# One subtraction in two of the experts' output stage moved from VectorE to GpSimd, the picked rows' sums respaced, and the joint with the scores reordered

## The chip, the cores and the metric

The program runs on one core of one Trainium2 chip. The metric is the device time of one execution in microseconds (us), lower is better; the kernel before was run three times and its median is the figure to compare with. TensorE (PE), VectorE (DVE), ScalarE (ACT), GpSimd (POOL) and SyncE (SP, which only starts transfers) each run their own queue in order and wait on semaphores.

## What is computed

The reference is a block of attention, retention and a product-key expert layer, followed by two more layers. The change touches only the output of the expert layer (`peer`), whose 16,384 experts are pairs of 128 by 128 keys:

```python
u_sel = jnp.take(u_tab, idx, axis=0)
h = jnp.einsum('bthkd,btd->bthk', u_sel, xb)
a = (jax.nn.gelu(h.astype(jnp.float32)) * g).astype(xb.dtype)
return jnp.einsum('bthk,bthkd->btd', a, jnp.take(v_tab, idx, axis=0))
```

There are 256 tokens of 1,024 features; each token picks 16 experts in each of 8 heads.

## The kernel before, in words

The kernel does not gather for most tokens. It treats the expert layer as dense: the scores' stage multiplies every token with every row of `u` (128 tiles of 128 experts), puts gelu times gate into `table` (128 experts on the partitions, 128 tiles, 256 tokens), and the output stage multiplies `table` with every row of `v`, again in 128 tiles of 128 rows by 1,024 columns. A float32 product is made of parts: a value is split into a high part (a rounded copy, made on ScalarE) and a low part (the value less its high part, a subtraction).

The output stage handles tile t as follows.
- SyncE loads `rows_raw` (512 KB) into a ring of eight (`ROWS_RING`); tile t+8 may be loaded once TensorE has used tile t (`v_rounds`). From tile 72 on it also puts five weight units of 1 MB for the next stage between the rows.
- ScalarE makes `rows_hi` of tile t (L1893, a ring of two, so it waits until tile t-2 is used), then `a_hi` of tile t+2 (L1881) and a copy for the second token block (L1882).
- VectorE makes `a_lo` of tile t+1 (L2647: `table` less `a_hi`, 192 tokens wide) and then `rows_lo` of tile t (L2654, 1,024 wide).
- TensorE (`output`) does ten matmuls of 512 columns: L957 with `rows_hi` and `a_hi`, L961 and L963 with `a_lo`, L966 with `rows_lo`. In the last tile the four output places are finished one after the other, so L966 comes after two matmuls there.

64 tokens (`SPARSE`) are left out of the dense product and gathered after all: 64 indirect transfers (`fetch_rows`, L3126, issued by GpSimd) bring 128 picked rows of `v` each into `gathered`, a ring of three, and 64 sums (`selected_sum`, L2643 on VectorE) add them, each weighted by its activation, into `sparse_sum` in PSUM. The activations come from `kept_hidden` in DRAM by 64 more indirect transfers (`fetch_hidden`, L3119), in batches of 16. Two adds (L2662) bring `sparse_sum` into `X`.

The order is written out by hand. Sum n stands behind `rows_lo` of tile `SUM_TILE[n]` in VectorE's queue. GpSimd's queue runs over the same 128 tiles; `FETCH_TILE` and `rows_tile` say at which one it issues each transfer. The rows of sum n go into the ring place of sum n-3 and so wait for it (`sparse_used`). The joint between the stages is the code around the last two tiles of scores (tiles 126 and 127), whose chain is `hidden_lo_part` (ACT, L1829), `hidden_sum` (DVE, L2591), `hidden_gelu_of_sum` (ACT, L1836), `hidden_into_table` (POOL, L3094).

## Time and profile before

| | us |
|---|---|
| three runs, median (lowest, highest) | 1702.26 (1699.45, 1706.89) |
| the profiled execution's own time | 1702.0 |
| its span in the trace | 1700.2 |
| TensorE busy in the span | 1661.1 (98%) |
| VectorE, ScalarE, GpSimd busy | 1084.2, 959.3, 1119.6 |
| the output stage, first L957 to last L966 | 706.2 to 1016.1 |

The profile lists, for each stretch of the span, how long every engine was busy, the clock granted to TensorE (1.00 is the full 2.4 GHz, 0.50 the lower level of 1.2 GHz), and the share in which the 16 DMA engines were busy. A row of the timeline has its start and length in us, the engine, the line of the kernel, what is written and read, and in brackets the idle time of that engine just before and what ended it. The recorded length of an indirect transfer on GpSimd also holds time in which GpSimd's queue stood at the wait behind it.

### The profile page before, as it was taken

How to read it: one execution, taken by the hardware profiler on the slowest of the kernel's cores; microseconds unless marked ns; L12 is line 12 of the kernel's file. 1: busy time of each engine (PE TensorE's matmuls, PEld its weight loads, DVE VectorE, ACT ScalarE, POOL GpSimd, SP SyncE). 2: the span in 40 equal slices, each digit the busy share in tenths (PEclk: the TensorE clock that was granted, in tenths of full speed). 3: DMA queues.
4: the chain of work that ended last, by engine and by line, in shares of the span. 5: the costliest groups of instructions: out<-in, count | busy, mean ns of one | idle time of the engine just before them, and what ended most of it. 6: DMA issues, size and time to landing. Idle time of an engine off the chain costs nothing.

```text
span 1700.2 us, 32807 instructions
## 1 busy us (share of the span) xinstructions
PE 1661.1 (98%) x12070; PEld 1462.8 (86%) x12070; DVE 1084.2 (64%) x2040; ACT 959.3 (56%) x1542; POOL 1119.6 (66%) x506
## 2 busy tenths in 40 slices
PE   8999999999999999999999999999999999999998
PEld 6888889999999998878888778888888899888887
DVE  5324242997547676679999895455557975755555
ACT  5458553445544444556666557666567941356565
POOL 6965766788888888676665347666577451746563
PEclk9999999999999999999999999999999999999999
DMA  8544444566655555689999945465543412145552
GB/s 306 197 151 146 149 153 170 170 193 195 187 168 168 158 160 160 185 274 373 363 384 403 395 174 184 181 205 191 197 161 112 174 27 77 53 179 193 196 181 79
DMA packets 96002, 330.40 MB, mean 194 GB/s; under 512 B 32896, under 2 KB 33424, under 8 KB 78368
## 3 DMA queue, kind: packets, MB, share of 16 engines
q1 hardware_dynamic: 84448, 295.32, 51.6%
q0 software_dynamic: 11312, 33.68, 5.3%
q8 instruction: 65, 1.06, 0.3%
q14 instruction: 33, 0.27, 0.0%
q10 hardware_dynamic: 144, 0.07, 0.0%
HBM read 322.73 MB, written 5.24 MB: 193 GB/s over the span
## 4 chain that ended last, share of the span: by engine, by line
PE 74%; POOL 8%; issue 6%; DVE 5%; ACT 3%; DMA 3%; another core or an unknown queue 0%; POOLq 0%; DVEq 0%; ACTq 0%
PE bank L1086 8%; POOL rows_lo L3087 7%; PE bank L1107 7%; PE bank L894 7%; PE bank L966 5%; PE bank L1222 4%; PE bank L1090 4%; PE bank L900 4%; PE bank L637 4%; PE bank L643 4%; PE bank L638 4%; PE bank L926 2%; PE bank L957 2%; PE bank L963 2%; PE bank L961 2%
## 5 line engine op out<-in xcount | busy, mean ns | idle before, releaser
L3072 POOL TENSOR_TENSOR unit_lo<-unit_raw,unit_hi 128x2048 fp32r<-128x2048 f32 (+1 forms) x86 | 335.2, 3915 | 146.6 <-ACT unit_hi L1693 122.8
L3087 POOL TENSOR_TENSOR rows_lo<-rows_raw,rows_hi 128x1024 fp32r<-128x1024 f32 x128 | 309.2, 2417 | 73.1 <-ACT rows_hi L1813 46.0
L3162 POOL TENSOR_TENSOR up_lo<-up_raw,up_hi 128x2048 fp32r<-128x2048 f32 x22 | 111.3, 5058 | 156.3 <-ACT up_hi L1970 126.7
L1893 ACT ACTIVATE rows_hi<-rows_raw 128x1024 fp32r<-128x1024 f32 x128 | 135.8, 1061 | 113.6 <-PE bank L966 92.5
L2654 DVE TENSOR_TENSOR rows_lo<-rows_raw,rows_hi 128x1024 fp32r<-128x1024 f32 x128 | 161.8, 1264 | 23.8 <-ACT rows_hi L1893 20.7
L1693 ACT ACTIVATE unit_hi<-unit_raw 128x2048 fp32r<-128x2048 f32 x70 | 134.0, 1919 | 65.5 <-PE bank L643 36.8
L1086 PE MATMUL bank<-x_lo_hi,up_hi 128*128 128x512 f32 x640 | 159.8, 392 | 0.0
L900 PE MATMUL bank<-x_lo_hi,rows_lo 128*128 128x256 f32 x1024 | 143.3, 283 | 0.5 <-POOL rows_lo L3087 0.5
L900 PEld LDWEIGHTS bank<-x_lo_hi,rows_lo 128*128 128x128 f32 x1024 | 135.7, 190 | 6.4 <-POOL rows_lo L3087 0.9
L3126 POOL DMA_INDIRECT gathered<-in_v,picked_row x64 | 86.3, 1348 | 82.6 <-DVE bank L2643 53.1
L1086 PEld LDWEIGHTS bank<-x_lo_hi,up_hi 128*128 128x128 f32 x640 | 116.2, 189 | 21.6
L894 PE MATMUL bank<-x_lo_hi,rows_hi 128*128 128x512 f32 x512 | 132.5, 400 | 0.0
L896 PE MATMUL bank<-x_lo_hi,rows_hi 128*128 128x256 f32 x512 | 125.9, 283 | 0.0
L897 PE MATMUL bank<-x_lo_hi,rows_hi 128*128 128x256 f32 x512 | 125.6, 283 | 0.0
L1813 ACT ACTIVATE rows_hi<-rows_raw 128x1024 fp32r<-128x1024 f32 x64 | 67.7, 1059 | 84.2 <-PE bank L900 84.0
L1985 ACT ACTIVATE acc<-bank,param 128x256 f32<-128x256 f32 x88 | 49.7, 565 | 102.3 <-DVE bank L2760 102.3
L3166 POOL TENSOR_TENSOR down_lo<-down_raw,down_hi 128x2048 fp32r<-128x2048 f32 x22 | 101.6, 4619 | 8.4 <-ACT down_hi L1974 8.4
L894 PEld LDWEIGHTS bank<-x_lo_hi,rows_hi 128*128 128x128 f32 x512 | 91.6, 189 | 16.5
L896 PEld LDWEIGHTS bank<-x_lo_hi,rows_hi 128*128 128x128 f32 x512 | 98.3, 192 | 0.1
L897 PEld LDWEIGHTS bank<-x_lo_hi,rows_hi 128*128 128x128 f32 x512 | 98.3, 192 | 0.0
L3119 POOL DMA_INDIRECT stat<-kept_hidden,picked_place x64 | 76.8, 1200 | 32.0 <-issue 21.5
L1090 PEld LDWEIGHTS bank<-x_lo_hi,up_lo 128*128 128x128 f32 x640 | 87.3, 190 | 6.3
(513 smaller groups left out, 4235.3 us busy)
## 6 DMA issues: line engine op xcount, KB each, us to landing
...
rows_raw<-in_u SPq DMA_DIRECT2D x128, 512.0 KB
rows_raw<-in_v SPq DMA_DIRECT2D x128, 512.0 KB
...
```

The costliest lines, as they stand in the source:

```text
L894: mm(o[:, :], hi[:, k, :], x_both(k), start=k == 0, stop=False, skip_group_check=True)
L896: mm(o[:, SEQ:], hi[:, k, :], xu_hi[:, k, :], start=k == 0, stop=False)
L897: mm(o[:, SEQ:], hi[:, k, :], x_lo[:, k, :], start=False, stop=False)
L900: m = mm(o[:, SEQ:], lo[:, k, :], xu_hi[:, k, :], start=False, stop=k == KT - 1, skip_group_check=wide)
L1086: mm(o[:, :], tile(up_hi, k), x_both(k), start=k == 0, stop=False, skip_group_check=True)
L1090: t = mm(o[:, SEQ:], tile(lo, k), xf_hi[:, k, :], start=False, stop=k == KT - 1, skip_group_check=True)
L1107: t = mm(PS[4 + 2 * c + b][:, :], h[s][:, m, c * P:(c + 1) * P], w[s][:, m, b * 512:(b + 1) * 512], start=first and part == 0 and m == 0, ...
L1693: A(hi_tile(h)[:, :], unit_raw[SLOT_OF[n]][:, :], ACT.Copy).then_inc(S("unit_hi_ready"), 1)
L1893: A(rows_hi[q % 2][:, :], rows_raw[q][:, :], ACT.Copy).then_inc(S("v_hi_ready"), 1)
L2654: V.tensor_tensor(rows_lo[q][:, :], rows_raw[q][:, :], rows_hi_f[q % 2], ALU.subtract).then_inc(S("v_lo_ready"), 1)
L3072: return nc.gpsimd.tensor_tensor(unit_lo[SLOT_OF[n]][:, w], unit_raw[SLOT_OF[n]][:, w], hi, ALU.subtract)
L3087: nc.gpsimd.tensor_tensor(rows_lo[q][:, :], rows_raw[q][:, :], rows_hi_f[q % 2], ALU.subtract).then_inc(S("u_lo_ready"), 1)
```

## The change

1. The low parts of the activations (`a_lo`) of odd tiles are made by GpSimd, two tiles ahead, and those of even tiles by VectorE. TensorE waits on a semaphore for each parity. GpSimd's queue no longer waits for `v_hi_ready` at every tile; what paces it is `a_hi_ready` of tile t+2 at odd t.
2. The sums start at tile 22 and not 20, and are spread over 100 tiles and not 103, so the last is at tile 120 and not 121. The first batch of activations is fetched over 11 tiles and not 13. The rows of sum n are fetched at the tile of sum n-3 and not one later.
3. The two adds of `sparse_sum` into `X` stand at tiles 121 and 123 and no longer both in front of `rows_lo` of the last tile.
4. At the joint, ScalarE makes `rows_hi` and `a_hi` of the first output tiles before it finishes the last two tiles of scores; VectorE and GpSimd follow.

Two semaphores of later stages (`vv_ms`, `ys_ms`) become one, with the same waits.

```diff
-    SUM_TILE = [20 + n * 103 // PICKED for n in range(PICKED)]
-    FETCH_TILE = [4 + n * 13 // BATCH for n in range(BATCH)] + [SUM_TILE[n - n % BATCH - BATCH] + n % BATCH * 20 // BATCH for n in range(BATCH, PICKED)]
+    SUM_TILE = [22 + n * 100 // PICKED for n in range(PICKED)]
+    FETCH_TILE = [4 + n * 11 // BATCH for n in range(BATCH)] + [SUM_TILE[n - n % BATCH - BATCH] + n % BATCH * 20 // BATCH for n in range(BATCH, PICKED)]
...
-            def output(t, q, places=whole_tile, first=False, last=False):
+            def output(i, q, places=whole_tile, first=False, last=False):
+                t = i * ROWS_RING + q
...
-                pe.wait_ge(S("a_lo_ready"), t + 1)
+                pe.wait_ge(S("a_lo_odd_ready" if q % 2 else "a_lo_even_ready"), i * (ROWS_RING // 2) + (q // 2 + 1))
...
             with act.Fori(HALF_ROUND + 1, N_KEYS // ROWS_RING) as i:
                 half_round(i)
-            hidden_lo_part(N_KEYS - 2, ROWS_RING - 2)
-            hidden_gelu_of_sum(N_KEYS - 2, ROWS_RING - 2)
...
                         act.wait_ge(S("gates_applied"), GROUPS)
-                        for n in range(AHEAD):
-                            activations_hi(n, n)
+                        activations_hi(0, 0)
+                        hidden_lo_part(N_KEYS - 2, ROWS_RING - 2)
+                        activations_hi(1, 1)
+                        continue
+                    if first and q == 1:
+                        hidden_gelu_of_sum(N_KEYS - 2, ROWS_RING - 2)
                         hidden_lo_part(N_KEYS - 1, ROWS_RING - 1)
+                        activations_hi(2, 2)
                         hidden_gelu_of_sum(N_KEYS - 1, ROWS_RING - 1)
...
-                    if not (first and q == 0):
+                    if not (first and q == 0) and not (last and q == ROWS_RING - 1):
                         hidden_sum(n - 1, (q - 1) % ROWS_RING)
...
-            if upto >= 4:
-                ve.wait_ge(S("a_hi_ready"), 1)
-                V.tensor_tensor(a_lo[0][:, 0:DENSE], table[:, 0, 0:DENSE], a_hi_f[0], ALU.subtract).then_inc(S("a_lo_ready"), 1)
-            hidden_sum(N_KEYS - HALF_TILES - 1, ROWS_RING - 1)
...
+            activations_lo(0)
             for t in range(N_KEYS):
                 q = t % ROWS_RING
-                if t + 1 < N_KEYS:
+                if t % 2 and t + 1 < N_KEYS:
                     activations_lo(t + 1)
                 ve.wait_ge(S("v_hi_ready"), t + 1)
                 V.tensor_tensor(rows_lo[q][:, :], rows_raw[q][:, :], rows_hi_f[q % 2], ALU.subtract).then_inc(S("v_lo_ready"), 1)
+                if t == 0:
+                    for m in (2, 1):
+                        hidden_sum(N_KEYS - HALF_TILES - m, ROWS_RING - m)
                 for n in range(PICKED):
                     if SUM_TILE[n] == t:
                         selected_sum(n)
-                if t == N_KEYS - 2:
-                    for part in range(PARTS):
+                for part in range(PARTS):
+                    if t == SUM_TILE[-1] + 1 + 2 * part:
                         ve.wait_ge(S("sparse_used"), PICKED + part)
                         x = X[P - SPARSE:P, 1, :]
                         V.tensor_tensor(x, sparse_sum[part * SPARSE:(part + 1) * SPARSE, :], x, ALU.add).then_inc(S("sparse_used"), 1)
...
-            hidden_into_table(N_KEYS - HALF_TILES - 2, GROUPS)
...
-            rows_tile = [SUM_TILE[0] - 6] * GATHER_RING + [t + 1 for t in SUM_TILE[0:PICKED - GATHER_RING]]
-            hidden_into_table(N_KEYS - HALF_TILES - 1, GROUPS)
+            rows_tile = [SUM_TILE[0] - 6] * GATHER_RING + SUM_TILE[0:PICKED - GATHER_RING]
+            def activations_lo(t):
+                g.wait_ge(S("a_hi_ready"), 2 * t + 1)
+                nc.gpsimd.tensor_tensor(a_lo[t % A_RING][:, 0:DENSE], table[:, t, 0:DENSE], a_hi_f[t % A_RING], ALU.subtract).then_inc(S("a_lo_odd_ready"), 1)
+
+            activations_lo(1)
+            for m in (2, 1):
+                hidden_into_table(N_KEYS - HALF_TILES - m, GROUPS)
             for t in range(N_KEYS):
-                g.wait_ge(S("v_hi_ready"), t + 1)
+                if t % 2 and t + AHEAD < N_KEYS:
+                    activations_lo(t + AHEAD)
```

The order of the instructions shows three places. First ScalarE at the joint, before the change; `hidden_act` and `hidden_lo` belong to scores 126 and 127, `rows_hi` and `a_hi` to the output:

```order
L1829 ACTIVATE hidden_lo_124<-bank 128x256 [waits hidden_filled]
L1836 ACTIVATE hidden_act_125<-bank 128x256 [waits hidden_in_table,hidden_added]
L1893 ACTIVATE rows_hi0_118<-rows_raw0_102 128x1024 [waits hidden_filled,u0_loaded]
L1881 ACTIVATE a_hi0_130<-table_99 128x192 [waits gates_applied]
L1882 ACTIVATE a_lo0_134<-table_99 128x64
L1881 ACTIVATE a_hi1_131<-table_99 128x192
L1882 ACTIVATE a_lo1_135<-table_99 128x64
L1829 ACTIVATE hidden_lo_124<-bank 128x256 [waits hidden_filled]
L1836 ACTIVATE hidden_act_125<-bank 128x256 [waits hidden_in_table,hidden_added]
L1881 ACTIVATE a_hi2_132<-table_99 128x192
```

and after it:

```order
L1893 ACTIVATE rows_hi0_118<-rows_raw0_102 128x1024 [waits hidden_filled,u0_loaded]
L1881 ACTIVATE a_hi0_130<-table_99 128x192 [waits gates_applied]
L1882 ACTIVATE a_lo0_134<-table_99 128x64
L1831 ACTIVATE hidden_lo_124<-bank 128x256 [waits hidden_filled]
L1881 ACTIVATE a_hi1_131<-table_99 128x192
L1882 ACTIVATE a_lo1_135<-table_99 128x64
L1893 ACTIVATE rows_hi1_119<-rows_raw1_103 128x1024 [waits hidden_filled,u1_loaded]
L1838 ACTIVATE hidden_act_125<-bank 128x256 [waits hidden_in_table,hidden_added]
L1831 ACTIVATE hidden_lo_124<-bank 128x256 [waits hidden_filled]
L1881 ACTIVATE a_hi2_132<-table_99 128x192
L1882 ACTIVATE a_lo2_136<-table_99 128x64
L1838 ACTIVATE hidden_act_125<-bank 128x256 [waits hidden_in_table,hidden_added]
```

`rows_hi0` is now first and both steps of tile 126 stand behind it; `rows_hi1` has moved ahead of three steps.

VectorE over the last tiles, before (`X` with `bank` are the adds of `sparse_sum`):

```order
L2654 TENSOR_TENSOR rows_lo4_114<-rows_raw4_106,rows_hi0_118 128x1024 [waits v_hi_ready]
L2647 TENSOR_TENSOR a_lo2_136<-table_99,a_hi2_132 128x192 [waits a_hi_ready]
L2654 TENSOR_TENSOR rows_lo5_115<-rows_raw5_107,rows_hi1_119 128x1024 [waits v_hi_ready]
L2647 TENSOR_TENSOR a_lo3_137<-table_99,a_hi3_133 128x192 [waits a_hi_ready]
L2654 TENSOR_TENSOR rows_lo6_116<-rows_raw6_108,rows_hi0_118 128x1024 [waits v_hi_ready]
L2662 TENSOR_TENSOR X_52<-bank,X_52 64x1024 [waits sparse_used] x2
L2654 TENSOR_TENSOR rows_lo7_117<-rows_raw7_109,rows_hi1_119 128x1024 [waits v_hi_ready]
L2669 TENSOR_TENSOR X_52<-bank,X_52 128x512 [waits first_rows_summed] x2
```

and after:

```order
L2656 TENSOR_TENSOR rows_lo1_111<-rows_raw1_103,rows_hi1_119 128x1024 [waits v_hi_ready]
L2667 TENSOR_TENSOR X_52<-bank,X_52 64x1024 [waits sparse_used]
L2656 TENSOR_TENSOR rows_lo2_112<-rows_raw2_104,rows_hi0_118 128x1024 [waits v_hi_ready]
L2648 TENSOR_TENSOR a_lo0_134<-table_99,a_hi0_130 128x192 [waits a_hi_ready]
L2656 TENSOR_TENSOR rows_lo3_113<-rows_raw3_105,rows_hi1_119 128x1024 [waits v_hi_ready]
L2667 TENSOR_TENSOR X_52<-bank,X_52 64x1024 [waits sparse_used]
L2656 TENSOR_TENSOR rows_lo4_114<-rows_raw4_106,rows_hi0_118 128x1024 [waits v_hi_ready]
L2648 TENSOR_TENSOR a_lo2_136<-table_99,a_hi2_132 128x192 [waits a_hi_ready]
L2656 TENSOR_TENSOR rows_lo5_115<-rows_raw5_107,rows_hi1_119 128x1024 [waits v_hi_ready]
L2656 TENSOR_TENSOR rows_lo6_116<-rows_raw6_108,rows_hi0_118 128x1024 [waits v_hi_ready]
L2656 TENSOR_TENSOR rows_lo7_117<-rows_raw7_109,rows_hi1_119 128x1024 [waits v_hi_ready]
L2674 TENSOR_TENSOR X_52<-bank,X_52 128x512 [waits first_rows_summed] x2
```

The adds stand behind `rows_lo1` and `rows_lo3` of the last ring, and nothing is left in front of `rows_lo7`; only every second tile has an `a_lo`.

GpSimd from the first batch's end on, before (`stat` is an activation fetch, `gathered` a row fetch):

```order
L3119 DMA stat_56<-kept_hidden,picked_place_101 128x1
L3119 DMA stat_56<-kept_hidden,picked_place_101 128x1 [waits v_hi_ready] x2
L3119 DMA stat_56<-kept_hidden,picked_place_101 128x1 [waits v_hi_ready,hidden_gathered]
L3126 DMA gathered0_121<-in_v,picked_row_100 128x1024 [waits sparse_used,v_hi_ready]
L3119 DMA stat_56<-kept_hidden,picked_place_101 128x1
L3126 DMA gathered1_122<-in_v,picked_row_100 128x1024 [waits sparse_used,v_hi_ready]
L3119 DMA stat_56<-kept_hidden,picked_place_101 128x1
L3119 DMA stat_56<-kept_hidden,picked_place_101 128x1 [waits v_hi_ready]
L3126 DMA gathered2_123<-in_v,picked_row_100 128x1024 [waits sparse_used,v_hi_ready]
L3126 DMA gathered0_121<-in_v,picked_row_100 128x1024 [waits sparse_used,v_hi_ready]
```

and after:

```order
L3130 DMA gathered2_123<-in_v,picked_row_100 128x1024
L3136 TENSOR_TENSOR a_lo3_137<-table_99,a_hi3_133 128x192 [waits a_hi_ready]
L3136 TENSOR_TENSOR a_lo1_135<-table_99,a_hi1_131 128x192 [waits a_hi_ready]
L3136 TENSOR_TENSOR a_lo3_137<-table_99,a_hi3_133 128x192 [waits a_hi_ready]
L3130 DMA gathered0_121<-in_v,picked_row_100 128x1024 [waits sparse_used]
L3123 DMA stat_56<-kept_hidden,picked_place_101 128x1 [waits hidden_gathered]
L3136 TENSOR_TENSOR a_lo1_135<-table_99,a_hi1_131 128x192 [waits a_hi_ready]
L3130 DMA gathered1_122<-in_v,picked_row_100 128x1024 [waits sparse_used]
L3123 DMA stat_56<-kept_hidden,picked_place_101 128x1 x2
L3136 TENSOR_TENSOR a_lo3_137<-table_99,a_hi3_133 128x192 [waits a_hi_ready]
L3130 DMA gathered2_123<-in_v,picked_row_100 128x1024 [waits sparse_used]
L3123 DMA stat_56<-kept_hidden,picked_place_101 128x1
```

The subtractions stand between the fetches, row fetches wait for the sum alone, and the batch that was still being issued behind the first three row fetches is now complete before them.

## Rows read from the trace of the kernel before

**Rows 1.** The page: busy us, share of the span and instructions by engine

```profile
PE 1661.1 (98%) x12070; PEld 1462.8 (86%) x12070; DVE 1084.2 (64%) x2040; ACT 959.3 (56%) x1542; POOL 1119.6 (66%) x506
```

**Rows 2.** Windows of the output stage: length, busy us by engine, clock, DMA share, GB/s

```profile
706.20:757.00 50.80, 49.52 (x216) 40.39 (x216) 33.92 (x47) 33.35 (x72) 30.71 (x21) 1.00 0.83 259
757.00:872.00 115.00, 112.67 (x494) 92.62 (x495) 110.46 (x135) 71.44 (x147) 75.63 (x64) 1.00 0.97 361
872.00:986.00 114.00, 108.52 (x465) 87.44 (x464) 101.92 (x125) 69.37 (x140) 57.32 (x45) 0.99 1.02 398
986.00:1016.10 30.10, 27.02 (x109) 19.86 (x108) 28.51 (x27) 16.32 (x29) 13.73 (x9) 0.97 0.30 108
```

**Rows 3.** Timeline of TensorE, the places where it waited, and two tile starts

```profile
706.23 0.70 PE L957 MATMUL bank<-rows_hi,a_hi 128*128 128x512 f32 x2 [0.97 <-ACT a_lo L1882]
708.67 0.73 PE L966 MATMUL bank<-rows_lo,a_hi 128*128 128x512 f32 x2 [0.81 <-DVE rows_lo L2654]
709.70 0.62 PE L957 MATMUL bank<-rows_hi,a_hi 128*128 128x512 f32 x2
711.97 0.62 PE L957 MATMUL bank<-rows_hi,a_hi 128*128 128x512 f32 x2
...
758.47 0.73 PE L966 MATMUL bank<-rows_lo,a_hi 128*128 128x512 f32 x2 [1.91 <-DVE rows_lo L2654]
...
942.94 1.22 PE L966 MATMUL bank<-rows_lo,a_hi 128*128 128x512 f32 x2 [3.44 <-DVE rows_lo L2654]
...
1013.21 0.50 PE L966 MATMUL bank<-rows_lo,a_hi 128*128 128x512 f32 x1 [2.12 <-DVE rows_lo L2654]
```

**Rows 4.** Waits of the stage: who waited for whom, us, times, longest

```profile
POOL gathered L3126 <- DVE bank L2643: 53.1, 25, 4.6
...
DVE bank L2643 <- DMA gathered<-in_v,picked_row: 7.1, 5, 3.3
```

**Rows 5.** VectorE's three operations of the stage: ns minimum/median/maximum, first and last start

```profile
L2647 DVE TENSOR_TENSOR a_lo<-table,a_hi x127: 343/350/1446, 707.1 to 1006.8; 128x192 fp32r<-128x192 f32 x127
L2654 DVE TENSOR_TENSOR rows_lo<-rows_raw,rows_hi x128: 1208/1219/2315, 707.4 to 1011.9; 128x1024 fp32r<-128x1024 f32 x128
L2643 DVE SCALAR_TENSOR_TENSOR bank<-gathered,stat,bank x63: 1272/1281/1290, 758.3 to 996.7; 128x1024 f32<-128x1024 f32 x63
```

**Rows 6.** GpSimd's groups, 700 to 1012: count, busy us, mean ns

```profile
L3094 POOL TENSOR_TENSOR table<-hidden_act,table 128x256 f32 x2 | 1.5, 740 | 0.0
```

**Rows 7.** Chain of waits in the late gathers: start, us, what

```profile
879.26 8.12 DMA gathered<-in_v,picked_row
...
927.83 3.19 issue
```

**Rows 8.** Timeline of GpSimd: three fetches in a row, and a later one

```profile
794.25 1.09 POOL L3126 DMA_INDIRECT gathered<-in_v,picked_row  x1 [0.30 <-issue]
795.65 0.94 POOL L3119 DMA_INDIRECT stat<-kept_hidden,picked_place  x1 [0.30 <-issue]
796.90 1.09 POOL L3126 DMA_INDIRECT gathered<-in_v,picked_row  x1 [0.30 <-issue]
...
860.74 1.41 POOL L3126 DMA_INDIRECT gathered<-in_v,picked_row  x1 [3.07 <-DVE bank L2643]
```

**Rows 9.** Timeline of VectorE: the sum that used the transfer issued at 860.74

```profile
868.06 1.28 DVE L2643 SCALAR_TENSOR_TENSOR bank<-gathered,stat,bank 128x1024 f32<-128x1024 f32 x1
```

**Rows 10.** Timeline of VectorE over the last three tiles

```profile
1004.56 2.31 DVE L2654 TENSOR_TENSOR rows_lo<-rows_raw,rows_hi 128x1024 fp32r<-128x1024 f32 x1
...
1009.42 2.48 DVE L2662 TENSOR_TENSOR X<-bank,X 64x1024 f32<-64x1024 f32 x2
1011.93 1.23 DVE L2654 TENSOR_TENSOR rows_lo<-rows_raw,rows_hi 128x1024 fp32r<-128x1024 f32 x1
```

**Rows 11.** Timeline of GpSimd over the last tiles

```profile
1009.37 1.30 POOL L3072 TENSOR_TENSOR unit_lo<-unit_raw,unit_hi 128x512 fp32r<-128x512 f32 x1 [1.07 <-ACT rows_hi L1893]
```

**Rows 12.** Timeline of ScalarE at the joint

```profile
704.64 1.05 ACT L1893 ACTIVATE rows_hi<-rows_raw 128x1024 fp32r<-128x1024 f32 x1
```

20 lines of the change are left out of this document (10 added, 10 removed).

## The prediction

> **What bounds the kernel now.** I read the page first. TensorE is busy for 98% of the span [rows 1], so time can only come from places where it waits. The change touches one stage, so I turn to the windows of that stage. A tile takes 711.97 - 709.70 = 2.27 us from L957 to L957 when nothing is late [rows 3], and 128 tiles would take 290.2. The stage takes 1016.1 - 706.2 = 309.9, so 19.7 us are lost there, and this is all that the change can win. The windows say where. At ten matmuls a tile, the second stretch (115.0 us, x494) would need 112.0 and loses 3.0; the third (114.0 us, x465) would need 105.4 and loses 8.6; the last (30.1 us, x109) would need 24.7 and loses 5.4; the first loses the other 1.8, and 0.97 stands in front of it [rows 2, 3].
>
> Next comes the timeline of TensorE, for what ends each wait. Nearly always it is `rows_lo` L2654 on VectorE [rows 3]. VectorE is busy for 110.5 of 115.0 us in the second stretch [rows 2], and yet TensorE runs at full pace there, so VectorE is nearly but not quite the bound. What makes it late is in the waits: 7.1 us in five waits for a picked row's transfer [rows 4]. They all lie in the third stretch, where the DMA engines are busy for 1.02 of the time at 398 GB/s, against 0.97 at 361 before [rows 2]. A gather takes 8.12 us from its issue there [rows 7]. In the second stretch one issued at 860.74 was used at 868.06 with no idle before the sum, so it took at most 7.3 [rows 8, 9].
>
> **The change part by part.** Durations come from the profiled execution, whose own time is 1702.0, 0.3 below the median of 1702.26. I sum against 1702.0.
>
> *The joint.* ScalarE's `rows_hi` of tile 0 is at 704.64 because two steps of tile 126 stand before it [rows 12]. It then makes both `a_hi`, and TensorE waits 0.97 for them; `rows_lo` of tile 0 follows late and costs another 0.81 of idle, so that tile 0 took 3.47 = 709.70 - 706.23 and lost 1.20 [rows 3]. Now `rows_hi` comes first, some 2 us earlier, and both waits go: 2.2 us. What is late next is tile 1: its `rows_lo` stands behind both `hidden_sum` on VectorE and may meet GpSimd's `hidden_into_table` (0.74 [rows 6]). I charge 0.6 for that (at least nothing, at most two such meetings, 1.5). Sum **-1.6** (-2.2 to -0.7).
>
> *The first batch.* The idle 1.91 at 758.47 [rows 3] is VectorE standing at the activations of the first sums: the last of the batch were issued behind the first three row fetches. With the new table the batch is out by tile 14 and needed at tile 22, eight tiles (18 us) later, and nothing else is late there. TensorE lost 2.5 us in tiles 21 and 22 (the idle, a slow restart and a catch-up). **-2.5** (-2.5 to -1.9).
>
> *The end.* The two adds take 2.48 and stand in front of the last `rows_lo`, for which TensorE waits 2.12 [rows 3, 10]. After the move they lie behind `rows_lo` of tiles 121 and 123, where VectorE has 0.3 to 1 us a tile free: 2.1 to win, and what follows the stage moves up with it. Against this, `rows_lo` in these tiles takes 2.31 instead of 1.22 [rows 5, 10], because GpSimd's `unit_lo` pieces (1.30 alone [rows 11]) hold it up; one piece delays it by 1.1. The pieces stay, and three or four `a_lo` of about 0.6 are now added on GpSimd, while VectorE saves 0.27 for each (its start-to-start). That is 0.3 each and some of the adds' length, together 0.6. **-1.5** (-2.3 to -0.5).
>
> *The sums' spacing.* This has a price. Gather n can only start when sum n-3 is done, so what counts is the distance from `SUM_TILE[n-3]` to `SUM_TILE[n]`, four or five tiles. Four tiles are 9.07 us. In the busy stretch a sum (1.28 [rows 5]), the answer of GpSimd (about 0.8) and the transfer (8.12 [rows 7]) make 10.2, so a distance of four is 1.1 short. By the table of before, eleven distances are of four tiles, and those after tile 72 end at tiles 77, 85, 98, 106 and 114; the five waits of VectorE [rows 4] are at four of these and at 108. By the new table there are twenty, ten of them after tile 72, ending at 76, 79, 82, 90, 93, 101, 104, 107, 115 and 118. But where two overlap, the first wait lengthens the second distance, which leaves six: 76, 82, 90, 101, 107 and 115. The third stretch loses 8.6 now, and 3.19 of this is one late start of GpSimd at 927.83 [rows 7], with nothing waited for that the profile shows; it led to the idle of 3.44 and a slow restart (1.22 for the next pair instead of 0.73 [rows 3]), together some 5. I take six waits at 0.9 and no such late start, 5.4, plus 0.7 because the gathers are denser (0.64 and not 0.62 a tile) on engines that are full: 6.1 instead of 8.6. **-2.5** (-7 with every wait absorbed by VectorE's new slack, +1.4 with ten waits at 1.0).
>
> *VectorE's and GpSimd's load.* Over five tiles (11.33 us) VectorE has five `rows_lo` at about 1.15 from start to start, five `a_lo` at 0.27 and 3.1 sums at 1.2: 10.8. It now loses 2.5 `a_lo` and gains 0.1 sum: 10.2. GpSimd has, in the 20 of 25 tiles in which activations are fetched, four of these at 1.25 and 3.2 row fetches at 1.40 (795.65 to 796.90, 794.25 to 795.65 [rows 8]): 9.5 of 11.33. It gains 2.5 subtractions. GpSimd at 192 columns has no row; `hidden_into_table` at 256 takes 0.74 [rows 6] and `unit_lo` at 512 takes 1.30 [rows 11], so 0.0022 a column and 0.6 for 192. With a mean wait of 0.35 for VectorE's `rows_lo` to end, 2.4: 11.9 of 11.33, late by 0.6 per five tiles. A low part is needed 5.6 us after it could be made, so that does not reach TensorE, but the row fetches behind it start later, and in the second stretch the four-tile distances have little to spare (9.07 against 1.28 + 0.8 + at most 7.3 = 9.4). Ten such distances at 0.1: **+1.0** (0 to +12, see the rivals). The extra register instruction in TensorE's loop is costed at nothing, hidden by 2.27 us of matmuls queued ahead; uncovered it would be some 0.05 for half of 128 tiles, 3.
>
> Sum: -1.6 - 2.5 - 1.5 - 2.5 + 1.0 = -7.1, so **1702.0 - 7.1 = 1694.9, given as 1695**.
>
> **A rule of the Trainium skill against the rows.** The rows show that the two engines keep each other out: `rows_lo` 2.31 and not 1.22 beside a `unit_lo` piece [rows 5, 10]. SBUF — State Buffer, section "Who interferes with whom", in the Trainium skill has it that VectorE with two inputs in SBUF and a GpSimd instruction that reads SBUF exclude each other for the whole instruction, while a VectorE instruction with one such input does not contend. By that rule the trace agrees at the end of the stage, the sums (other input in PSUM) are free, and it speaks against this change; what it gives here is the second rival.
>
> **The rivals.**
> - *The gathers stop holding VectorE (0.25).* For it: VectorE gains 0.6 per five tiles, row fetches no longer wait for `v_hi_ready`, and GpSimd waits 53.1 us for VectorE's sums [rows 4], so has time. Against it: the DMA engines are at 1.02 [rows 2] and cannot answer faster. The third stretch would fall from 8.6 to about 2 and the second pay nothing: -1.6 - 2.5 - 1.5 - 6.6 = -12.2, 1690.
> - *The subtractions on GpSimd take VectorE's time (0.12).* Each of the 63 would hold up a `rows_lo` by its whole 0.6: five tiles cost VectorE 10.2 + 1.5 = 11.7, over 11.33 by 0.4, and 20 such groups lose 7. Against it: `a_hi` of tile t+2 is ready just after `rows_lo` of tile t has started, so mostly GpSimd waits and then runs beside a sum or VectorE's idle time. 1694.9 + 7 = 1702.
> - *GpSimd's queue becomes late (0.13; the one on the other side).* Place: tiles 22 to 40, 47 to 65 and 72 to 90. If each subtraction waits a whole `rows_lo` (1.2) and not 0.35, five tiles cost 9.5 + 2.5 x 1.8 = 14.0, late by 2.7; even half of it, 1.3, over the twelve groups of these stretches is 16 us, which comes back in part in the five tiles between, and each late fetch makes VectorE stand at its sum. About 13 lost: 1708, and 1715 with all. It decides from a mean wait of about 0.8 on.
>
> **How the numbers follow.** The forecast has 0.5, its own range being 1691 to 1699 (the ends of the terms, not all at once). The rivals have 0.25, 0.12 and 0.13. 0.5% is 8.5 us, about what a measurement of this kernel can tell from no change, so faster means below 1693.8: the first rival and a bit over a quarter of the forecast, 0.40. Slower, above 1710.8, is under half of the last rival, 0.06. The rest is 0.54. For the range I leave out one in ten on each side: 1686 to 1705.
>
> **What would show it.** Start of the first output matmul within 0.2 us of the last one of the scores, and tile 0 in 2.3. No wait for activations at tile 22. Idle before L966 in the last tile below 0.5. Waits of VectorE for gathered rows: about six in the third stretch, each near 1 us, and their total near 6. `a_lo` on GpSimd 0.6 alone and 1 on the mean; GpSimd's answer to a sum still near 0.8. The forecast is wrong if these waits spread to tiles before 72, if a wait for `a_lo` shows on TensorE, or if the third stretch keeps its late start on GpSimd.

## The result: slower, and the profile after

The changed kernel takes **1708.65 us** (median of 14 runs, 1705.21 to 1715.41), the kernel before 1701.78 in the same sessions (14 runs, 1699.17 to 1707.73). The ratio is 1.0041 with an interval of 1.0028 to 1.0053: 7.0 us slower, where 7.1 faster was forecast. The spans of the two profiled executions differ by as much, 1707.3 against 1700.2. In what follows a loss of a tile is its time beyond 2.27, the time of a tile in which nothing is late [rows 3].

The page of the changed kernel, busy time by engine, to be laid beside [rows 1]:

```profile
PE 1664.7 (98%) x12070; PEld 1459.9 (86%) x12070; DVE 1073.0 (63%) x1976; ACT 959.1 (56%) x1542; POOL 1181.9 (69%) x570
```

VectorE has 64 instructions less and only 11 us less work; GpSimd has 64 more and 62 us more work, nearly 1 us for each. TensorE's instructions are the same ones. Now the windows of the output stage of the changed kernel, cut at the starts of tiles 22, 72 and 116; the columns are those of [rows 2]:

```profile
704.90:758.60 53.70, 51.07 (x222) 41.02 (x221) 32.77 (x36) 33.32 (x71) 41.96 (x33) 1.00 0.78 245
758.60:883.30 124.70, 118.08 (x502) 92.53 (x500) 109.70 (x110) 72.98 (x150) 100.69 (x89) 1.00 0.95 340
883.30:990.90 107.60, 102.85 (x441) 81.44 (x440) 94.56 (x98) 65.84 (x133) 79.17 (x67) 1.00 1.03 406
990.90:1023.80 32.90, 30.58 (x129) 24.18 (x128) 27.62 (x26) 18.72 (x34) 20.20 (x14) 0.95 0.35 128
```

The same four pieces of the kernel before, cut at its own starts of these tiles:

```profile
706.20:759.50 53.30, 50.55 (x220) 41.25 (x221) 36.42 (x49) 33.35 (x72) 32.30 (x22) 1.00 0.82 256
759.50:874.30 114.80, 113.94 (x502) 93.63 (x500) 110.22 (x136) 72.90 (x150) 75.08 (x63) 1.00 0.98 365
874.30:982.90 108.60, 103.12 (x442) 82.98 (x441) 96.55 (x117) 65.87 (x133) 55.47 (x43) 0.98 1.02 400
982.90:1016.10 33.20, 30.12 (x122) 22.44 (x121) 31.61 (x31) 18.36 (x32) 14.54 (x9) 0.97 0.37 132
```

The loss is in one place. Tiles 22 to 71 took 114.8 and now take 124.7; the other three pieces changed by +0.4, -1.0 and -0.3. Before, this was the piece that ran at full pace. The waits of the changed kernel over the stage say for what (us in all, times, longest), against [rows 4]:

```profile
POOL gathered L3130 <- DVE bank L2644: 23.9, 19, 2.8
DVE bank L2644 <- DMA gathered<-in_v,picked_row: 18.8, 14, 2.4
...
PEld bank L968 <- DVE rows_lo L2656: 16.9, 22, 2.5
POOL a_lo L3136 <- ACT a_hi L1881: 16.4, 11, 4.0
PEld bank L963 <- POOL a_lo L3136: 13.1, 15, 1.6
...
PE bank L963 <- POOL a_lo L3136: 7.3, 13, 1.2
```

TensorE's weight loads (PEld) wait 13.1 us in 15 places for GpSimd's `a_lo`, a wait that did not exist before, and its matmuls (PE) 7.3. These are mostly the same stands, seen once on each of two queues that overlap, so the two numbers are not to be added; the cost is nearer to 13 than to 20. VectorE waits 18.8 for gathered rows where it waited 7.1, and GpSimd waits 23.9 for VectorE's sums where it waited 53.1: its slack is what went. The next two fences show one such wait. GpSimd of the changed kernel, tiles 5 to 13, before any row is gathered:

```profile
717.51 0.96 POOL L3123 DMA_INDIRECT stat<-kept_hidden,picked_place  x1
718.77 1.21 POOL L3123 DMA_INDIRECT stat<-kept_hidden,picked_place  x1 [0.30 <-issue]
720.28 1.96 POOL L3123 DMA_INDIRECT stat<-kept_hidden,picked_place  x1 [0.30 <-issue]
722.27 0.61 POOL L3136 TENSOR_TENSOR a_lo<-table,a_hi 128x192 fp32r<-128x192 f32 x1
...
725.11 1.67 POOL L3123 DMA_INDIRECT stat<-kept_hidden,picked_place  x1 [0.30 <-issue]
...
733.88 1.96 POOL L3123 DMA_INDIRECT stat<-kept_hidden,picked_place  x1 [0.30 <-issue]
735.86 0.61 POOL L3136 TENSOR_TENSOR a_lo<-table,a_hi 128x192 fp32r<-128x192 f32 x1
```

TensorE of the changed kernel at the end of the last of these rows:

```profile
736.52 0.73 PE L963 MATMUL bank<-rows_hi,a_lo 128*128 128x512 f32 x2 [1.19 <-POOL a_lo L3136]
```

In these tiles GpSimd is never idle beyond the 0.30 in front of a fetch. The low part of tile 13 comes out of its queue at 736.47, and TensorE had been ready for 1.19.

### The profile page after: what moved, and what is told of

The parts are those of the page before. It is cut to its first block, busy times and chain, and to the rows that moved or that the text cites. A ratio compares the mean times of both kernels' runs of the same rounds, so it can differ in the third digit from the quotient of the medians.

```text
span 1707.3 us, 32794 instructions
## 1 busy us (share of the span) xinstructions
PE 1664.7 (98%) x12070; PEld 1459.9 (86%) x12070; DVE 1073.0 (63%) x1976; ACT 959.1 (56%) x1542; POOL 1181.9 (69%) x570
## 4 chain that ended last, share of the span: by engine, by line
PE 68%; POOL 14%; issue 6%; DMA 4%; DVE 4%; ACT 3%; POOLq 0%; DVEq 0%; SPq 0%; ACTq 0%
PE bank L1088 8%; POOL rows_lo L3092 7%; PE bank L894 7%; PE bank L1109 7%; PE bank L1224 4%; PE bank L1092 4%; PE bank L900 4%; PE bank L637 4%; PE bank L643 4%; PE bank L638 4%; POOL stat L3123 3%; DMA gathered<-in_v,picked_row 3%; PE bank L968 3%; PE bank L926 3%; POOL gathered L3130 2%
## 5 line engine op out<-in xcount | busy, mean ns | idle before, releaser
L2656 DVE TENSOR_TENSOR rows_lo<-rows_raw,rows_hi 128x1024 fp32r<-128x1024 f32 x128 | 165.3, 1295 | 33.5 <-ACT rows_hi L1893 33.3
L3130 POOL DMA_INDIRECT gathered<-in_v,picked_row x64 | 87.0, 1360 | 39.4 <-DVE bank L2644 23.9
L3123 POOL DMA_INDIRECT stat<-kept_hidden,picked_place x64 | 82.0, 1281 | 17.3 <-issue 17.0
L2644 DVE SCALAR_TENSOR_TENSOR bank<-gathered,stat,bank 128x1024 f32<-128x1024 f32 x63 | 80.8, 1283 | 19.0 <-DMA gathered<-in_v,picked_row 18.8
```

Source lines behind the costliest of these rows:

```text
L2656: V.tensor_tensor(rows_lo[q][:, :], rows_raw[q][:, :], rows_hi_f[q % 2], ALU.subtract).then_inc(S("v_lo_ready"), 1)
L3123: nc.gpsimd.indirect_dma_start(picked_h[:, n:n + 1], None, kept.rearrange("e p (t o) -> (e p t) o", o=1), bass.IndirectOffsetOnAxis(ap=pic ...
L3130: nc.gpsimd.indirect_dma_start(gathered[n % GATHER_RING][:, :], None, d_v.rearrange("a b d -> (a b) d"), bass.IndirectOffsetOnAxis(ap=pick ...
```

## Experiments

Each kernel was timed in alternation with the kernel before. Differences below are the ratio of the two, applied to 1702. The medians alone give up to 2.4 us more (1702.67 - 1691.42 = 11.3 for kernel 1), so a single difference is not to be read closer than its interval.

| kernel | median us | ratio (interval) | difference |
|---|---|---|---|
| changed | 1708.65 | 1.0041 (1.0028 to 1.0053) | +7.0 |
| 1 changed, without the move | 1691.42 | 0.9948 (0.9935 to 0.9961) | -8.9 |
| 2 before, with the move alone | 1709.96 | 1.0047 (1.0032 to 1.0062) | +8.0 |
| 3 adds alone | 1699.68 | 0.9989 (0.9980 to 0.9998) | -1.9 |
| 4 joint alone | 1698.96 | 0.9980 (0.9967 to 0.9994) | -3.4 |
| 5 respacing alone | 1697.85 | 0.9971 (0.9957 to 0.9986) | -4.9 |
| 6 changed, 48 fetches left out | 1695.09 | 0.9959 (0.9944 to 0.9974) | -7.0 |
| 7 joint, adds, first batch sooner | 1700.52 | 0.9993 (0.9980 to 1.0005) | -1.2 |
| 8 changed, `rows_lo` from PSUM | 1686.87 | 0.9920 (0.9892 to 0.9949) | -13.6 |
| 9 changed, move from tile 93 on | 1691.83 | 0.9945 (0.9930 to 0.9959) | -9.4 |
| 10 sums' table alone | 1698.00 | 0.9981 (0.9971 to 0.9991) | -3.2 |
| 11 changed, with the old tables | 1707.88 | 1.0036 (1.0023 to 1.0050) | +6.1 |
| 12 changed, new table of sums only | 1708.03 | 1.0039 (1.0027 to 1.0052) | +6.6 |

### The move, taken out and put in alone (1, 2)

Kernel 1 is the changed one with all low activations on VectorE again, and GpSimd's queue paced by `v_hi_ready` again:

```diff
-                if t % 2 and t + 1 < N_KEYS:
+                if t + 1 < N_KEYS:
                     activations_lo(t + 1)
...
-                if t % 2 and t + AHEAD < N_KEYS:
-                    activations_lo(t + AHEAD)
+                g.wait_ge(S("v_hi_ready"), t + 1)
```

> The changed kernel with all low parts of the activations back on VectorE and GpSimd's queue paced by v_hi_ready as before; spacing, adds and joint stay changed. Theory Q (GpSimd's queue is full once its fetches' waits for VectorE are counted, so the move makes low parts and gathers late): faster than before by 3 to 7 us, about 1697, no TensorE wait for a_lo, VectorE's waits for gathered rows below 9 us in total. Rival S (the new spacing, with twenty four-tile distances instead of eleven, is what costs): slower than before by 4 to 8 us, waits for gathered rows still near 18 us.

Kernel 2 is the reverse: the kernel before, with these lines and their semaphores as in the change, and nothing else of it.

> The kernel before with the move alone (odd a_lo on GpSimd two tiles ahead, its queue paced by them, one semaphore for each parity). Q: slower than before by 7 to 15 us, TensorE waits for a_lo from GpSimd some 15 to 25 us, among them in the tiles before 20 where only activations are fetched. S: within 2 us of before or faster, hardly any wait for a_lo.

Measured: 1691.42 and 1709.96. Theory Q holds in both, in kernel 1 with a gain (8.9) above its 3 to 7; in kernel 2 the weight loads wait only 7.5 us for `a_lo`, where 15 to 25 were expected. The move is the whole loss. Without it the other parts win 8.9; with it they win nothing that can be told (+8.0 alone, +7.0 with them). Between kernel 1 and the changed kernel the move costs 15.9 (by the two intervals, some 13 to 19; 17.4 between the two traces). Kernel 1 runs tiles 22 to 71 at full pace. Its windows of these tiles and of the next 44:

```profile
755.30:868.70 113.40, 113.40 (x502) 93.75 (x501) 110.71 (x135) 73.01 (x150) 74.75 (x64) 1.00 0.99 377
868.70:976.40 107.70, 102.59 (x441) 81.74 (x440) 96.78 (x118) 65.84 (x133) 56.42 (x44) 1.00 1.02 403
```

113.4 for 50 tiles is 2.27 a tile, with VectorE doing all 50 low parts and busy 110.7. VectorE was not too full: in these tiles there was nothing for the move to win.

### How full GpSimd was (6, 8, 9)

Groups of GpSimd in tiles 22 to 71 of the kernel before (busy us, mean ns, idle before and what ended it):

```profile
L3126 POOL DMA_INDIRECT gathered<-in_v,picked_row x31 | 39.7, 1281 | 29.1 <-DVE bank L2643 16.9 <-issue 8.4 <-ACT rows_hi L1893 3.8
L3119 POOL DMA_INDIRECT stat<-kept_hidden,picked_place x32 | 35.4, 1105 | 9.8 <-issue 8.2 <-ACT rows_hi L1893 1.5
```

and in the same tiles of the changed kernel:

```profile
L3130 POOL DMA_INDIRECT gathered<-in_v,picked_row x32 | 40.8, 1275 | 15.3 <-DVE bank L2644 6.0 <-issue 5.7 <-DVE bank L2641 3.5
L3123 POOL DMA_INDIRECT stat<-kept_hidden,picked_place x32 | 37.3, 1166 | 8.9 <-issue 8.7
L3136 POOL TENSOR_TENSOR a_lo<-table,a_hi 128x192 fp32r<-128x192 f32 x25 | 22.6, 904 | 0.9 <-ACT a_hi L1881 0.5
```

Leave aside the idle time before a fetch for which the profile shows no wait, called issue (16.6 before), since 0.30 of it goes with nearly every fetch. What is left of GpSimd's idle time before was 29.1 + 9.8 - 16.6 = 22.3 us in 114.8. The 25 low parts take 22.6. They would use up all of it, also the part in which GpSimd had to wait for a sum. In the changed kernel the stretch holds 100.7 busy, 14.4 issue and some 10 of waits, 9.5 of them for sums of VectorE. Work and issue alone are 115.1, 1.7 more than the 113.4 of full pace; the rest of the loss is in these waits.

So fullness is not the whole of it. The row fetches go into a ring of three and must wait for a sum, and the sum waits for the rows: VectorE stands 9.3 us for them in these tiles, in five places. A queue with room makes up for such a stand, a full one passes it on. How the loss divides between the two is argued from these numbers and was not tried by itself. Nor is the room a threshold: kernel 1 has 113.4 - 74.8 - 11.6 = 27.0 us of idle time beside issue in these tiles, more than the 22.6 of the low parts, and they cost it 11.3.

Two experiments give GpSimd its room back in different ways. Kernel 6 leaves out 48 of the 64 fetches of activations, and the waits for them, so that three of the four batches of sums use weights that are not theirs:

```diff
-                    if FETCH_TILE[n] == t:
+                    if FETCH_TILE[n] == t and n < BATCH:
                         fetch_hidden(n)
```

> The changed kernel with 48 of the 64 activation fetches left out (the sums of these batches use stale numbers), the move kept. Theory Q (GpSimd's queue is full): with 48 x 1.5 us gone from it, TensorE's waits for a_lo fall from 20.4 us to those of the tiles before 20 (about 3) and the time to 1692 or below, near the run without the move. Rival L (what costs is that each subtraction takes the read port from VectorE's rows_lo, whatever else GpSimd does): at least 8 of the 17 us that the move cost stay, 1700 or above.

Measured: 1695.09, 14.0 below the changed kernel. Rival L, with 1700 or more, is out; the 1692 of theory Q is missed by 3. Three waits of TensorE's weight loads for `a_lo` are left, 3.9 us, those at tiles 13, 15 and 19, ahead of the fetches left out (3.5 us lost in these tiles). Its tiles 22 to 71 and its GpSimd in them:

```profile
758.60:872.20 113.60, 113.60 (x503) 93.85 (x502) 106.55 (x110) 73.02 (x150) 86.21 (x57) 1.00 1.00 372
```

```profile
L3128 POOL DMA_INDIRECT gathered<-in_v,picked_row x32 | 58.5, 1829 | 27.3 <-DVE bank L2644 22.7 <-DVE bank L2641 3.5 <-issue 1.1
L3134 POOL TENSOR_TENSOR a_lo<-table,a_hi 128x192 fp32r<-128x192 f32 x25 | 28.8, 1152 | 1.4 <-ACT a_hi L1881 0.9
```

Here each fetch and each low part is longer than in the changed kernel (1.83 and 1.15), and it costs nothing, as GpSimd has 26 us of waits for sums left. The length of a piece of work on GpSimd does not cost by itself; it costs where the queue has no room for it. Kernels 6 and 8 also keep the move's pacing of GpSimd's queue (by `a_hi_ready` and not `v_hi_ready`), so the pacing alone is not what costs in these tiles.

Kernel 8 asks why the fetches are long. VectorE's `rows_lo` subtracts a PSUM bank instead of `rows_hi` in SBUF, so the rows' low parts are other numbers, with the same instruction, size and waits:

```diff
-  V.tensor_tensor(rows_lo[q][:, :], rows_raw[q][:, :], rows_hi_f[q % 2], ALU.subtract).then_inc(S("v_lo_ready"), 1)
+  V.tensor_tensor(rows_lo[q][:, :], rows_raw[q][:, :], banks[:, 0:2 * 512], ALU.subtract).then_inc(S("v_lo_ready"), 1)
```

> The changed kernel with VectorE's rows_lo reading rows_raw and a PSUM bank in place of rows_hi (so with one SBUF input; the low parts are wrong), everything else and GpSimd's whole list of work kept. If a fetch on GpSimd waits for a running VectorE operation with two SBUF inputs: nearly all indirect transfers are 0.94 to 0.97 us long, the means fall from 1.28 and 1.36 to about 1.0, a_lo on GpSimd falls from 0.91 to about 0.6, waits for a_lo fall below 5 us, and the time to 1695 or below. If the number of instructions in the queue is the cause and not these waits: lengths and time as in the changed kernel.

Measured: 1686.87, the fastest of all, and as expected for a fetch that waits for VectorE. GpSimd over its stage, and its tiles 22 to 71:

```profile
L3123 POOL DMA_INDIRECT stat<-kept_hidden,picked_place x64 | 61.1, 954 | 17.4 <-issue 16.6
L3130 POOL DMA_INDIRECT gathered<-in_v,picked_row x64 | 60.9, 952 | 69.1 <-DVE bank L2644 57.4 <-issue 7.3 <-DVE bank L2641 4.3
L3136 POOL TENSOR_TENSOR a_lo<-table,a_hi 128x192 fp32r<-128x192 f32 x64 | 39.1, 611 | 33.6 <-ACT a_hi L1881 32.8
```

```profile
754.70:868.40 113.70, 113.62 (x501) 93.74 (x500) 103.61 (x110) 73.01 (x150) 76.23 (x89) 1.00 0.99 371
```

125 of the 128 fetches are below 1 us, and a low part takes 0.61, though GpSimd does exactly what it does in the changed kernel, where the three took 1.28, 1.36 and 0.91 on the mean over the stage. So the rest of their length was waiting for VectorE's `rows_lo`, and without it the move costs nothing in these tiles (113.7), the added register instruction of TensorE's loop included. VectorE gains as well: its `rows_lo` take 1.22 on the mean in these tiles and not 1.29. That is not what held the changed kernel up, since VectorE is busy there for 109.7 of 124.7, and kernel 1 keeps full pace with 110.7.

The text ahead of the prediction says that the recorded length of a fetch also holds time in which the queue stood at the wait behind it. The rows do not bear this out: the first fetch below, of kernel 8, took 0.95, and the wait of 1.38 behind it stands by itself:

```profile
713.19 0.95 POOL L3123 DMA_INDIRECT stat<-kept_hidden,picked_place  x1 [0.30 <-issue]
715.52 0.60 POOL L3136 TENSOR_TENSOR a_lo<-table,a_hi 128x192 fp32r<-128x192 f32 x1 [1.38 <-ACT a_hi L1881]
```

Kernel 8 is also 4.7 below kernel 1, while no kernel has the PSUM operand without the move. How much of the 4.7 is the move's own gain once the fetches are short stays open.

Kernel 9 puts the move where there is room. GpSimd makes odd low parts only from tile 93 on, after its last fetch of activations:

```diff
+    FROM = 93
...
-                if t % 2 and t + 1 < N_KEYS:
+                if t + 1 < N_KEYS and (t % 2 or t + 1 < FROM):
                     activations_lo(t + 1)
...
-                if t % 2 and t + AHEAD < N_KEYS:
+                if t < FROM - AHEAD:
+                    g.wait_ge(S("v_hi_ready"), t + 1)
...
+                if t % 2 and FROM <= t + AHEAD < N_KEYS:
                     activations_lo(t + AHEAD)
```

> The changed kernel, but GpSimd makes the odd low parts only of tiles 93 to 127, behind its last activation fetch; VectorE makes the others and GpSimd is paced by the leading parts before, as before the change. Theory G (the move costs because GpSimd's queue is full while it also makes the activation fetches): the wait of TensorE for a_lo from GpSimd is under 1 us in all, and the time is that of the changed kernel without the move (1691, within 2). Rival M (a low part on GpSimd costs about 0.27 us each wherever it stands, 17 us for 63 of them): 17 low parts cost 4 to 5 us, so 1695 to 1697.

Measured: 1691.83, the time of kernel 1, and no wait of TensorE for `a_lo` from GpSimd. Its 18 low parts took up to 1.53 and 0.83 in the median. Rival M, with a price for each low part wherever it stands (1695 to 1697), is out. The move is free there, and it wins nothing.

### The other parts alone (3, 4, 5, 7, 10)

Kernel 3 is the kernel before with the two adds spread as in the change:

```diff
-                if t == N_KEYS - 2:
-                    for part in range(PARTS):
+                for part in range(PARTS):
+                    if t == SUM_TILE[-1] + 1 + 2 * part:
```

> The kernel before with the two adds of sparse_sum moved behind rows_lo of tiles 122 and 124. If the adds in front of the last rows_lo cost their 2.1 us of TensorE's wait: faster by 1.5 to 2.5 us. If the four or five tiles before, in which VectorE and unit_lo on GpSimd keep each other out, take it back: within 0.7 us of before.

Measured: -1.9 (-3.4 to -0.3), as the first branch has it, and the wait before the last tile's L966 is gone.

Kernel 4 is the kernel before with the joint reordered as the change has it (`rows_hi` of tile 0 first, then the two steps of tiles 126 and 127 between the leading parts, both `hidden_sum` behind the first `rows_lo`).

> The kernel before with the joint's new order alone. If the joint gains as the changed kernel's trace has it (first output matmul 1.3 us earlier, tile 0 without a wait): faster by 1.5 to 2.5 us. If the time is given back at the first stand for activations at tile 21: first output matmul 1.3 us earlier, tile 22 at the same time as before, end within 0.7 us.

Measured: -3.4 (-5.6 to -1.0), which holds the 1.5 to 2.5 of the first branch. The trace shows 1.6: tile 22 starts at 757.87 instead of 759.51.

Kernel 5 is the kernel before with the three lines on the spacing alone.

```diff
-    SUM_TILE = [20 + n * 103 // PICKED for n in range(PICKED)]
-    FETCH_TILE = [4 + n * 13 // BATCH for n in range(BATCH)] + ...
+    SUM_TILE = [22 + n * 100 // PICKED for n in range(PICKED)]
+    FETCH_TILE = [4 + n * 11 // BATCH for n in range(BATCH)] + ...
...
-            rows_tile = [SUM_TILE[0] - 6] * GATHER_RING + [t + 1 for t in SUM_TILE[0:PICKED - GATHER_RING]]
+            rows_tile = [SUM_TILE[0] - 6] * GATHER_RING + SUM_TILE[0:PICKED - GATHER_RING]
```

> The kernel before with the three tables alone (sums from tile 22 over 100 tiles, first batch over 11, row fetches at the tile of the sum three before). The run without the move was 11.3 us faster, adds and joint alone 2 to 4 each, so 5 to 6 are left for the tables: faster by 4 to 6 us if it is their sum, with no wait for activations at the first sum (2.5 us) and without the late start of GpSimd that costs 4.5 us at tile 99 in the kernel before. If the four-tile distances cost what the prediction gave them (six waits of 0.9): faster by 1 to 3 us.

Measured: -4.9 (-7.3 to -2.4), the sum of the first branch. Tile 22 starts at 757.21, 2.3 earlier, and tile 99 loses 0.85 instead of 4.58.

Kernel 7 has joint, adds and of the spacing only the fetches of the first batch over 11 tiles instead of 13.

> The kernel before with joint, adds and only the first batch of activations earlier (11 tiles, not 13); sums still from tile 20 over 103, row fetches still a tile later. It tells the first batch from the rest of the tables. If the late gather at tile 99 comes from the old tables: the stand at tile 21 goes, the 4.5 us at tile 99 stay, about 1694 to 1696. If not: as the run without the move, 1691.

Measured: -1.2. Both branches fell, 1694 to 1696 and 1691: it is less than joint and adds give together. The stand before the first sum has grown, and what the joint won is lost there. VectorE of this kernel at that sum, and of the kernel before:

```profile
756.03 0.18 DVE L2637 TENSOR_TENSOR stat<-stat 128x16 f32<-128x16 f32 x1 [4.54 <-DMA stat<-kept_hidden,picked_place]
```

```profile
755.53 0.17 DVE L2638 TENSOR_TENSOR stat<-stat 128x16 f32<-128x16 f32 x1 [2.45 <-DMA stat<-kept_hidden,picked_place]
```

The last fetch of the batch left at 748.01 instead of 749.62 (in kernel 4, with the joint and the old table, at 747.72), and yet its activations landed 0.5 later; VectorE, 1.6 ahead by the better joint, only stands longer. TensorE waits longer too, and its clock falls. Its first row in kernel 7:

```profile
758.97 1.22 PE L966 MATMUL bank<-rows_lo,a_hi 128*128 128x512 f32 x2 [4.01 <-DVE rows_lo L2654]
```

and its windows there, with a granted clock of 0.50 in 759 to 762, the lower of its two levels (1.2 GHz):

```profile
757.00:759.00 2.00, 0.03 (x1) 0.03 (x1) 2.00 (x4) 0.00 (x0) 1.37 (x2) 0.81 0.24 92
759.00:762.00 3.00, 3.00 (x7) 2.42 (x8) 2.78 (x4) 0.86 (x1) 2.39 (x3) 0.50 0.48 131
```

In the kernel before, after an idle of 1.91 [rows 3], the clock stayed at 1.00 in 759 to 762. That is not a rule: kernel 3, which is the same up to there, idled for the same 1.91, and its clock was 0.64:

```profile
759.00:762.00 3.00, 3.00 (x11) 2.33 (x10) 3.00 (x5) 1.46 (x3) 2.39 (x3) 0.64 0.62 184
```

So tiles 21 and 22 lose 7.1 in kernel 7, against 2.5 in the kernel before, 3.8 in kernel 3 and 4.1 in kernel 4. The 1.3 and 1.6 of kernels 3 and 4 are the clock of one execution. Of the 4.6 of kernel 7 the longer stand is 2.1 (4.01 - 1.91), and the rest goes with its lower clock. A reason why the fetches hardly leave sooner is in GpSimd's rows of kernel 7:

```profile
739.01 1.96 POOL L3121 DMA_INDIRECT stat<-kept_hidden,picked_place  x1 [0.30 <-issue]
741.27 1.91 POOL L3121 DMA_INDIRECT stat<-kept_hidden,picked_place  x1 [0.30 <-ACT rows_hi L1891]
```

With 0.30 before it, a fetch of 1.96 takes 2.26, which is one tile: these two leave one to a tile, whatever the table asks for.

Kernel 10 has only the new table of sums (first line of kernel 5's diff).

> The kernel before with the table of sums changed alone (first sum at tile 22 instead of 20, over 100 tiles); the activation fetches of the first batch keep their 13 tiles, and each later row fetch stays a tile behind its sum. Theory S (the stand at tiles 20 to 22 ends because the first sum comes two tiles later, and not because the fetches go out sooner): no loss at tile 21, 1.5 to 3 us off it, and the time 1698 to 1701. If it is the fetches that do it, the loss at tiles 21 and 22 stays at 2 us or more and the time is 1702. If the third stretch's loss at tile 99 (4.6 us) depends on the table alone, it goes as well, and the time is 1697 to 1699 as with the whole respacing; if it needs the row fetch a tile earlier, it stays.

Measured: -3.2 (-4.9 to -1.5), 1698.00, as Theory S has it. The loss at tile 21 is gone (tile 22 starts at 757.16), and tile 99 loses 0.67. Both gains of the respacing come from the sums' table, that is, the first by asking for the activations two tiles later, not by fetching them sooner.

### Do the parts add up under the move? (11, 12)

> The changed kernel with the tables of before (first sum at tile 20, first batch over 13 tiles, each row fetch a tile after its sum): joint, adds and move, without the respacing. Theory A (the parts add up): adds -1.9, joint -3.4, move alone +8.0 on 1702 give 1704.7. Theory I (the respacing and the move spoil each other, since the full queue of GpSimd then carries the denser fetches; alone the respacing gained 4.9): this kernel is faster than the changed one, at 1703 to 1706 against 1708.7, so that the respacing, which gains 4.9 without the move, costs 3 to 5 with it. If the respacing has no part in it, the time is 1712 or more (1708.7 and the 4.9 given back).

> The changed kernel with its table of sums, but the first batch over 13 tiles and each row fetch a tile after its sum, as before the change. If the denser first batch and the earlier row fetches are what spoils the respacing under the move, the waits of TensorE for a_lo at tiles 13, 15 and 19 (3.5 us in all) shrink and the time is 1702 to 1705; if the sums' table itself does it, it stays at 1708 to 1710.

Kernel 11 is the changed kernel with the three old lines of kernel 5's diff, kernel 12 with the second and third of them. Measured: 1707.88 and 1708.03. All three times expected of kernel 11 fell. For kernel 12 the second one held (1708 to 1710), though the waits for `a_lo` went as in the first. The respacing neither costs 3 to 5 under the move nor gives its 4.9: the time is the same with it and without. The kind of wait changes, though. With the old tables TensorE's weight loads wait 3.5 for `a_lo` from GpSimd instead of 13.1, but 25.3 for `rows_lo` instead of 16.9, in the waits of kernel 11 (the PE lines are again the same stands seen on the other queue):

```profile
PEld bank L968 <- DVE rows_lo L2656: 25.3, 25, 2.5
...
PE bank L968 <- DVE rows_lo L2656: 16.2, 16, 2.1
...
PEld bank L963 <- POOL a_lo L3136: 3.5, 2, 2.8
...
PE bank L963 <- POOL a_lo L3136: 2.6, 2, 2.4
```

The four kernels that have the move from tile 1 on, all fetches and both operands of `rows_lo` in SBUF (2, 11, 12 and the changed one) lie between 1707.9 and 1710.0, whatever else they have; their tiles 22 to 71 take 126.6, 124.4, 126.2 and 124.7. In all four GpSimd's work and issue in these tiles come to more than the 113.4 of full pace: 117.6, 115.6, 115.7 and 115.1. This fits a queue that bounds these tiles, with the wait now at one consumer of it, now at another. That the whole times agree is no proof of it: kernel 12 loses 4.5 in tile 91 alone, where the other three lose less than 0.4, and what starts that stand was not followed up.

## Why the prediction was wrong

Its terms, beside what was measured (without the move where a run has it so):

| term | forecast | measured |
|---|---|---|
| joint | -1.6 | -1.6 in the trace of kernel 4, -3.4 (-5.6 to -1.0) timed |
| first batch | -2.5 | -2.3 at tile 22 (kernels 5 and 10) |
| end | -1.5 | -1.9 (kernel 3) |
| spacing, third stretch | -2.5 | -4.9 with the first batch (kernel 5), so -2.6 |
| these four | -8.1 | -8.9 (kernel 1) |
| VectorE's and GpSimd's load | +1.0 (0 to +12) | +15.9 |

**The step that failed** is the load of GpSimd: "four of these at 1.25 and 3.2 row fetches at 1.40 ...: 9.5 of 11.33". These two figures came from three fetches in a row [rows 8] that happened to be short. Of the 128 fetches in the trace of before 102 took over 1 us, up to 2.0, and I took the extra length for the queue standing at the wait behind them, a thing that costs nothing. It was time that the queue could not use. In tiles 22 to 71 (the groups above) a fetch took 1.11 and 1.28 on the mean, with 0.30 before it, so the busy five tiles cost 4 x 1.41 + 3.2 x 1.58 = 10.7 of 11.33, and not 9.5. The 2.4 for the added low parts was fair: 0.91 each on the mean, 2.3 for 2.5 of them. The sum is then 13.0 and not 11.9, late by about 1.7 for every five tiles and not by 0.6.

With it failed the next step, "a low part is needed 5.6 us after it could be made, so that does not reach TensorE". By an estimate from these figures, four such groups in a row are late by 6.7, more than 5.6, before the five tiles without fetches of activations let the queue catch up. The runs show TensorE's weight loads waiting 13.1 us for `a_lo`, VectorE waiting 9.3 for rows in tiles 22 to 71, where 1.0 was charged, and 3.5 lost in tiles 13, 15 and 19, which neither the term nor a rival named. The move cost 15.9 in place of +1.0, outside the term's own 0 to +12.

**The rival named the right queue, for another reason.** "GpSimd's queue becomes late" gave 1708, and 1708.65 was measured. Of the 11.3 lost in tiles 22 to 71, 7.5 lie in tiles 22 to 40 and 47 to 65, which it named, and 3.7 in the tiles between and behind; in the third place that it named, tiles 72 to 90, the changed kernel loses 3.5 and kernel 1 3.2, so next to nothing is the move's. It had the lateness, 1.3 in five tiles, from low parts that wait long, and was to decide "from a mean wait of about 0.8 on". The mean wait of a low part was 0.91 - 0.61 = 0.3, as forecast (0.35); the lateness came from the fetches. That its number is so near is luck in part. The chance of 0.13 followed from the wrong sum. GpSimd's idle time in the stretch (22 us beside issue) against 25 low parts at the forecast's own 0.95 would have shown that no room was left.

**The other rivals.** The gathers did not stop holding VectorE: its waits for rows rose from 7.1 to 18.8. That GpSimd's subtractions take VectorE's time is so, but small: `rows_lo` grew from 1.22 to 1.29 in tiles 22 to 71, 3.5 us in all, on an engine that had them to spare.

**The signs.** Two of the three signs of a wrong forecast appeared: waits for gathered rows ahead of tile 72, and a wait for `a_lo` on TensorE. The third, the late start of GpSimd in the third stretch, did not. Two small slips changed nothing: the losses of the four stretches add up to 18.8 and not 19.7, as the cuts count 1,284 matmuls for 1,280, and GpSimd makes 64 low parts, not 63.

**VectorE had nothing to give.** The prediction let VectorE's saving count in the distances of the gathers. Kernel 1 keeps all low parts on VectorE and loses nothing in tiles 22 to 71, and kernel 9 moves 18 of them late and is no faster.

**The joint** went as told: in the changed kernel the first output matmul is at 704.93, tile 0 takes 2.29, and 0.28 is lost in tile 1 where 0.6 was charged.

**The first batch** had the right size for a wrong reason. The batch was not "out by tile 14": in kernel 5 its last fetch left at 744.99, in tile 16. In kernel 7 the sooner fetches give nothing, and in kernel 10 the later first sum gives all of it.

**The end** was right at the last tile and paid for in part a few tiles earlier. TensorE in the changed kernel:

```profile
1005.98 0.73 PE L968 MATMUL bank<-rows_lo,a_hi 128*128 128x512 f32 x2 [2.06 <-DVE rows_lo L2656]
...
1020.84 0.50 PE L968 MATMUL bank<-rows_lo,a_hi 128*128 128x512 f32 x1 [0.26 <-DVE rows_lo L2656]
```

The idle of 2.12 [rows 3] is 0.26. The 2.06 falls in tiles 121 and 122, which lose 3.9 together (1.6 in the kernel before). GpSimd stood 1.65 at its wait for `a_hi` there and then ran two `unit_lo` pieces in one go; VectorE's two subtractions beside them took 1.41 and 2.29:

```profile
1001.65 0.60 POOL L3136 TENSOR_TENSOR a_lo<-table,a_hi 128x192 fp32r<-128x192 f32 x1 [1.65 <-ACT a_hi L1881]
1002.21 2.63 POOL L3077 TENSOR_TENSOR unit_lo<-unit_raw,unit_hi 128x512 fp32r<-128x512 f32 x2
```

Without the move the two tiles lose 1.8 (kernel 1). How much of the 3.9 is the order on GpSimd was not tried.

**What stays open.** The late start of GpSimd at 927.83 [rows 7], which the sum took as gone, is a matter of the tables and of the move: tile 99 loses 4.0 to 5.4 us in the kernels with the old tables and without the move (before, 3, 4 and 7), and by at most 1.2 in all others. What GpSimd does in these 3 us no row shows. That the joint is worth 3.4 timed and 1.6 in the trace is within its interval and was not followed up. The adds and the joint add nothing that can be told under the move: kernels 2 and 11, which differ by them, lie at +8.0 and +6.1 where alone they give 5.3.
